# A PEER transformer kernel on one core: the weighted sum of V rows in four 64x64 tiles of the array, two picks at once

**Trace summary.** One profiled execution on the slowest core, in us unless ns is written; L12 is line 12 of the kernel. 1 busy time (PEld: TensorE's weight loads), 2 busy tenths in 40 slices (PEclk: granted clock), 3 DMA queues, 4 the chain that ended last, 5 costly groups with the idle time before them and its releaser, 6 DMA issues.

```text
span 2987.7 us, 22514 instructions
## 1 busy us (share of the span) xinstructions
PE 2377.0 (80%) x6625; PEld 1130.7 (38%) x6625; DVE 1672.9 (56%) x4029; ACT 680.6 (23%) x1598; POOL 1636.7 (55%) x1575
## 2 busy tenths in 40 slices
PE   4598895789878887888986787798783888887777
PEld 0145663345333333444432232344442444333222
DVE  1316535788765446677765444202647788674442
ACT  0014531122222222222222222203111222222222
POOL 0000003777777777777777777200105777777774
PEclk9899878899999999999998999997786999999999
DMA  9931014999999999999999999523016999999997
GB/s 369 384 116 58 1 43 151 380 404 406 403 392 398 409 409 378 386 404 388 396 383 406 409 409 409 196 84 115 0 37 246 383 407 392 386 382 409 409 409 279
DMA packets 289959, 928.14 MB, mean 311 GB/s; under 512 B 27206, under 2 KB 51798, under 8 KB 288934
## 3 DMA queue, kind: packets, MB, share of 16 engines
q0 software_dynamic: 225184, 823.20, 70.6%
q1 hardware_dynamic: 64656, 103.50, 9.8%
HBM read 925.46 MB, written 1.15 MB: 310 GB/s over the span
## 4 chain that ended last, share of the span: by engine, by line
PE 36%; POOL 26%; DMA 19%; issue 11%; DVE 6%; ACT 2%; SPq 0%; DVEq 0%; ACTq 0%; POOLq 0%
PE bank L719 15%; POOL work L1146 13%; POOL work L1155 13%; DMA work<-in_peer_u,work 8%; PE bank L506 7%; DMA work<-in_peer_v,work 7%; DMA wring<-in_ada_w 4%; PE bank L686 4%; PE bank L520 3%; PE bank L578 1%; PE bank L639 1%; PE bank L556 1%; PE bank L461 1%; DVE work L1585 1%; DVE work L1360 0%
## 5 line engine op out<-in xcount | busy, mean ns | idle before, releaser
L719 PE MATMUL bank<-work,diag 128*128 128x512 f32 x3072 | 1511.7, 637 | 430.7 <-ACT diag L1022 268.2
L1585 DVE CUSTOM_DVE_ANT_0 work<-work 128x1024 f32<-128x1024 f32 x768 | 936.8, 1225 | 676.5 <-DMA work<-in_peer_u,work 671.6
L719 PEld LDWEIGHTS bank<-work,diag 128*128 128x128 f32 x3072 | 586.1, 201 | 1257.5 <-issue 881.4
L1155 POOL DMA_INDIRECT work<-in_peer_v,work x768 | 807.1, 1051 | 251.3 <-issue 182.2
L1146 POOL DMA_INDIRECT work<-in_peer_u,work x768 | 800.5, 1042 | 234.2 <-issue 234.2
L1022 ACT ACTIVATE diag<-cst,mod_rows 128x128 f32<-128x128 f32 x768 | 291.9, 397 | 970.3 <-PE bank L719 744.3
L506 PE MATMUL bank<-wring,work 128*128 128x512 f32 (+1 forms) x544 | 215.9, 560 | 2.2 <-ACT work L861 2.2
L686 PE MATMUL bank<-wring,work 128*128 128x256 f32 x768 | 194.2, 411 | 4.2 <-ACT work L1004 2.3
L686 PEld LDWEIGHTS bank<-wring,work 128*128 128x128 f32 x768 | 162.5, 212 | 58.6 <-issue 35.5
L1102 POOL DMA_DIRECT2D mod_rows<-mod_dram x7 | 3.8, 550 | 326.9 <-PE bank L566 235.6
L506 PEld LDWEIGHTS bank<-wring,work 128*128 128x128 f32 x544 | 100.7, 196 | 116.9 <-issue 116.9
(11 more groups left out here) (185 smaller groups left out, 1688.7 us busy)
## 6 DMA issues: line engine op xcount, KB each, us to landing
wring<-in_ada_w SPq DMA_DIRECT2D x24, 2048.0 KB, 14.2
wring<-in_peer_wq SPq DMA_DIRECT2D x24, 1024.0 KB, 15.9
work<-in_peer_u,work POOLq DMA_INDIRECT x768, 7.4
work<-in_peer_v,work POOLq DMA_INDIRECT x768, 7.8
wring<-in_gla_w_in SPq DMA_DIRECT2D x6, 2048.0 KB, 8.0
mod_rows<-mod_dram POOLq DMA_DIRECT2D x7, 1024.0 KB, 5.4
wring<-in_attn_w_in SPq DMA_DIRECT2D x3, 2048.0 KB, 9.6
wring<-in_attn_w_out SPq DMA_DIRECT2D x2, 2048.0 KB, 7.8
```

The source lines that it names most:

```text
L719: mm = pe.matmul(bank[2 * s + half][:, :], diag[:, k % DIAGS, :], v_rows[:, n % RING, half * WBLK:(half + 1) * WBLK], start=first, stop=la ...
L1155: pool.indirect_dma_start(v_rows[:, n % RING, :], None, expert_v, bass.IndirectOffsetOnAxis(idx[:, g % KEPT, k:k + 1], 0)).then_inc(v_in[n ...
L1585: dve.tensor_tensor_reduce(u_rows[:, m % RING, :], u_rows[:, m % RING, :], ffn_in[:, tiles[i // PEER_HEADS], :], 1.0, 0.0, ALU.mult, ALU.a ...
```

**Starting point.**

| | before |
|---|---|
| median of the timed runs | 2975.69 us (2969.51 to 2990.3) |
| profiled execution, its own time | 2989.58 us |
| span of its profile | 2987.7 us |
| mean granted TensorE clock | 0.899 of full speed |
| TensorE matmul busy | 2377.0 us (80%) |
| VectorE busy | 1672.9 us (56%) |
| ScalarE busy | 680.6 us (23%) |
| GpSimd busy | 1636.7 us (55%) |
| DMA moved | 928.14 MB, mean 311 GB/s over the span |

**Reference program.**

```python
def peer_ffn(h, w_query, sub_keys, u, v):            # 8 heads, 16 picks, 16384 experts
    ...                                              # scores, two top-16, experts, gates
    def block(args):                                 # 128 tokens
        tb, eb, gb = args
        act = jax.nn.gelu(jnp.einsum('td,thkd->thk', tb, jnp.take(u, eb, axis=0)), approximate=False)
        return jnp.einsum('thk,thkd->td', gb * act, jnp.take(v, eb, axis=0))
    ...
for layer in range(2):
    ...                                              # adaln, mixer
    x_lat = x_lat + g2 * peer_ffn(f_lat, ...)
    if layer == 0:
        x_ctx = x_ctx + cg2 * peer_ffn(f_ctx, ...)
```

**Patch.** Two picks are combined at once. The even pick's V rows lie as before, token t on partition t. The odd pick's rows are gathered with a second index list whose two halves of 64 tokens are exchanged, so that tokens 64 to 127 lie on partitions 0 to 63. The diagonals become 128x64 (two 64x64 diagonals, one above the other, from a new constant), the ring of diagonals has eight instead of four slots, and the weights of odd picks are copied with exchanged halves. For each half of the 1024 columns TensorE does four 64x64 products, one in each tile of the array: those of partitions 0 to 63 go to one bank and those of partitions 64 to 127 to another. So a token tile needs four banks (two partial sums for each column half); both token tiles of a phase use the same four, with a wait on `y_free` between them, and `add_y` adds two banks for each column half. Ring slots are freed in twos.

```diff
--- before.py
+++ after.py
@@ -29,6 +29,7 @@
 MOD_DIM = SECTIONS * D
 COL_GROUP = 32
 GROUPS = P // COL_GROUP
+HALF = P // 2
 
 HEAD_DIM = 64
 GRID_W = 64
@@ -62,7 +63,7 @@
 QSLOTS = 4
 KEPT = 32
 RING = 8
-DIAGS = 4
+DIAGS = 8
 PROB_BUFS = 4
 GATE_BUFS = 6
 LOWEST = -3.0e38
@@ -79,7 +80,8 @@
 C_IOTA = 1152
 C_CHUNK = 1168
 C_FOLD = 1170
-C_COLS = 1172
+C_HALF = 1172
+C_COLS = 1236
 
 
 def shape_constants():
@@ -106,6 +108,7 @@
     c[:, C_IOTA:C_IOTA + TOPK] = np.arange(TOPK)
     c[:, C_CHUNK] = i < CHUNK
     c[:, C_CHUNK + 1] = i >= CHUNK
+    c[:, C_HALF:C_HALF + HALF] = i[:, None] % HALF == np.arange(HALF)[None, :]
     for cond in range(2):
         c[:, C_FOLD + cond] = i % COL_GROUP == cond
     return c
@@ -158,7 +161,7 @@
         cst = sb("cst", [P, C_COLS])
         work = sb("work", [P, 28672])
         stat = sb("stat", [P, 32])
-        diag = sb("diag", [P, DIAGS, P])
+        diag = sb("diag", [P, DIAGS, HALF])
         picks_u = sb("picks_u", [P, 80], U32)
         neg_best = sb("neg_best", [P, STEPS])
         bank = [es.enter_context(nc.psum_tensor(f"bank{i}", [P, WBLK], F32)) for i in range(8)]
@@ -213,6 +216,7 @@
             v = route[:, start:start + n]
             return v.rearrange("p (a b) -> p a b", a=dims[0]) if len(dims) == 2 else v
 
+        idx_odd = route_at(0, KEPT, TOPK // 2).bitcast(U32)
         best = at(11264, KEPT, TOPK)
         idx = at(11776, KEPT, TOPK).bitcast(U32)
         sums = route_at(768, TOPK * TOPK)
@@ -223,6 +227,7 @@
         act_gelu = route_at(1824, 2, TOPK)
         gate_num = route_at(1856, 2, TOPK)
         pick_weight = route_at(1888, 2, TOPK)
+        weight_odd = route_at(256, 2, TOPK // 2)
         gate_sum = route_at(1920, 2)
         top = route_at(1924, 2, TOPK)
         top_at = route_at(1956, 2, TOPK)
@@ -711,15 +716,22 @@
                 f, s, head = step_of(g)
                 n = g * TOPK + k
                 first, last = head + k == 0, (head, k) == (PEER_HEADS - 1, TOPK - 1)
-                if first and f:
-                    pe.wait_ge(y_free, 2 * (f - 1) + s + 1)
+                if first and f + s:
+                    pe.wait_ge(y_free, 2 * f + s)
                 pe.wait_ge(v_in[n % RING], 16 * (n // RING + 1))
                 pe.wait_ge(diag_ready, n + 1)
+                if k % 2 == 0:
+                    return
                 for half in range(2):
-                    mm = pe.matmul(bank[2 * s + half][:, :], diag[:, k % DIAGS, :],
-                                   v_rows[:, n % RING, half * WBLK:(half + 1) * WBLK],
-                                   start=first, stop=last, skip_group_check=True)
-                mm.then_inc(v_free, 1)
+                    cols = slice(half * WBLK, (half + 1) * WBLK)
+                    for m, swapped in ((n - 1, 0), (n, 1)):
+                        for r in range(2):
+                            at_in = slice(r * HALF, (r + 1) * HALF)
+                            c0 = (r ^ swapped) * HALF
+                            mm = pe.matmul(bank[2 * half + r][c0:c0 + HALF, :], diag[at_in, m % DIAGS, :],
+                                           v_rows[at_in, m % RING, cols], start=head + k == 1, stop=last,
+                                           tile_position=(r * HALF, c0), skip_group_check=True)
+                mm.then_inc(v_free, 2)
 
             def experts(f, prev, end):
 
@@ -1019,8 +1031,9 @@
                 n = g * TOPK + k
                 if n >= DIAGS:
                     act.wait_ge(v_free, n + 1 - DIAGS)
-                act.activation(diag[:, k % DIAGS, :], ident, ACT.Copy,
-                               scale=pick_weight[:, g % 2, k:k + 1]).then_inc(diag_ready, 1)
+                w = weight_odd[:, g % 2, k // 2:k // 2 + 1] if k % 2 else pick_weight[:, g % 2, k:k + 1]
+                act.activation(diag[:, n % DIAGS, :], cst[:, C_HALF:C_HALF + HALF], ACT.Copy,
+                               scale=w).then_inc(diag_ready, 1)
 
             def experts(f, prev, end):
 
@@ -1152,8 +1165,9 @@
                 n = g * TOPK + k
                 if n >= RING:
                     pool.wait_ge(v_free, n - RING + 1)
+                at_k = idx_odd[:, g % KEPT, k // 2:k // 2 + 1] if k % 2 else idx[:, g % KEPT, k:k + 1]
                 pool.indirect_dma_start(v_rows[:, n % RING, :], None, expert_v,
-                                        bass.IndirectOffsetOnAxis(idx[:, g % KEPT, k:k + 1], 0)
+                                        bass.IndirectOffsetOnAxis(at_k, 0)
                                         ).then_inc(v_in[n % RING], 16)
 
             def experts(f, prev, end):
@@ -1526,7 +1540,11 @@
                 link(dve.tensor_tensor(hot, hot, top_at.unsqueeze(1).to_broadcast([P, TOPK, 2, TOPK]), ALU.mult))
                 link(dve.tensor_reduce(best_pair[:, 0:TOPK], one_hot.rearrange("p (k j) -> p k j", k=TOPK), AX_X,
                                        ALU.add))
-                dve.tensor_copy(idx[:, step_at(f, s, head) % KEPT, :], best_pair[:, 0:TOPK]).then_inc(idx_ready, 1)
+                kept = step_at(f, s, head) % KEPT
+                odd = best_pair[:, 0:TOPK].rearrange("p (a b) -> p a b", b=2)[:, :, 1]
+                for r in range(2):
+                    dve.tensor_copy(idx_odd[r * HALF:(r + 1) * HALF, kept, :], odd[(1 - r) * HALF:(2 - r) * HALF, :])
+                dve.tensor_copy(idx[:, kept, :], best_pair[:, 0:TOPK]).then_inc(idx_ready, 1)
 
             def route_piece(n, f, s, head):
 
@@ -1545,8 +1563,13 @@
                 dve.wait_ge(gate_num_ready, g + 1)
                 link(dve.reciprocal(gate_sum[:, par:par + 1], gate_sum[:, par:par + 1]))
                 dve.wait_ge(gelu_ready, g + 1)
-                dve.scalar_tensor_tensor(pick_weight[:, par, :], act_gelu[:, par, :], gate_sum[:, par:par + 1],
-                                         gate_num[:, par, :], ALU.mult, ALU.mult).then_inc(weight_ready, 1)
+                link(dve.scalar_tensor_tensor(pick_weight[:, par, :], act_gelu[:, par, :], gate_sum[:, par:par + 1],
+                                              gate_num[:, par, :], ALU.mult, ALU.mult))
+                odd = pick_weight[:, par, :].rearrange("p (a b) -> p a b", b=2)[:, :, 1]
+                for r in range(2):
+                    ins = dve.tensor_copy(weight_odd[r * HALF:(r + 1) * HALF, par, :],
+                                          odd[(1 - r) * HALF:(2 - r) * HALF, :])
+                ins.then_inc(weight_ready, 1)
 
             def add_y(f, s):
 
@@ -1555,12 +1578,13 @@
                 dve.wait_ge(v_free, step_at(f, s, PEER_HEADS) * TOPK)
                 for half in range(2):
                     cols = slice(half * WBLK, (half + 1) * WBLK)
-                    b = bank[2 * s + half]
-                    link(dve.tensor_tensor(b[:, :], b[:, :], gate_rows[:, tile // LAT_TILES, cols], ALU.mult))
                     rows = xs[:, tile, cols]
-                    ins = dve.tensor_tensor(rows, rows, b[:, :], ALU.add)
-                    if half == 0:
-                        link(ins)
+                    for r in range(2):
+                        b = bank[2 * half + r]
+                        link(dve.tensor_tensor(b[:, :], b[:, :], gate_rows[:, tile // LAT_TILES, cols], ALU.mult))
+                        ins = dve.tensor_tensor(rows, rows, b[:, :], ALU.add)
+                        if half + r < 2:
+                            link(ins)
                 ins.then_inc(y_free, 1)
 
             def experts(f, prev, end):
```

**Forecast.** Transfers, topping out at 409 GB/s, were taken to bound the expert steps, with TensorE second. Gaining 40 to 45 us of a possible 52, a few us at phase ends, less small costs, gave 2976 - 43 = about 2933 us, range 2900 to 3050.

**Effect.** The kernel now needs 1.5% more time.

The changed kernel takes 3026.78 us (median of 4 runs, 3022.71 to 3031.82) against 2982.99 us before (4 runs): ratio 1.0152, 95% interval 1.0102 to 1.0201. It is slower by 1.5%, where 2933 us was forecast.

The account below looks back on a forecast made before the run.

Parts of the forecast that it names:

- The transfers hold the kernel: Expert steps: DMA engines at nine tenths or more in every full slice, rate topping out at 409 GB/s; TensorE second.
- about 2.6: Two POOL gathers of a pick plus issue waits, in us; some 41 us for 16 picks, against a 43 us step.
- POOL waits 41.1 us in 1000 us for TensorE, and that wait should nearly go: Ring of V rows in expert steps: TensorE work per step falls from 27.5 + 4.7 to about 14 + 5 us.
- the ends of phases, where only V rows are left, gain a few us: Two phase ends with only V rows left to gather: a gain of a few us.
- At 409 GB/s the slices would be 52 us shorter; I take 40 to 45 us: 26 full-flow slices averaging 398 GB/s would be 52 us shorter at 409; 40 to 45 us of it was counted.
- Two tiny copies ahead of the weights: Added copies, listed among the small things against the gain, with no time given.
- In fours at once they take 1.7 us: TensorE products of a pair of picks: sixteen of 512 columns, four at once, 1.7 us against 3.4 us for eight now.
- The wait for the shared banks is small: TensorE waiting for the addition of y, as both tiles share four banks: a small thing, no time given.
- The rival of tiles that overlap only in twos: TensorE, weight loads between: 45 us a step, about 3,080 us; slower by over 1% had chance 0.21 overall.

**Why the prediction was wrong.**

**The main cause.** The change was slower by 1.52% (1.0102 to 1.0201) because of the four small VectorE copies in each of the 48 steps that exchange the token halves of the odd picks' indices and weights. Put alone into the kernel before, with their results unused, they made it 1.43% slower (0.8 to 2.05%); taken out of the changed kernel, they left it at 1.0013 of before (0.9981 to 1.0044). Placed where no other engine waits for them they still cost 1.21% (0.65 to 1.76%), so it is not the later release. In the traces the added time stands in the gathers that GpSimd issues: one that begins while a VectorE dot product runs ends 0.8 us after that dot product, and lasts up to 2.0 us instead of 0.94 us. Such long gathers (over 1.2 us) rose from 217 to 271 in the changed kernel and to 295 with the copies alone, and only the steps with routing became longer (31 of them, 1369.0 to 1414.5 us), where VectorE has routing work between its dot products; 15 steps without routing stayed at 41 us each. The copies take 43 us on VectorE, and alone in the kernel before they added 41 us (36 us in the placement where no one waits); why the two are so close is not shown.

**"The transfers hold the kernel" — right at most in part.** The rate is 409 GB/s in the steps without routing, before and after. But there GpSimd issues two gathers of 512 KB in 0.94 + 0.30 + 1.02 + 0.30 = 2.56 us, which is the same 409 GB/s, so the ceiling alone does not say whether the DMA engines (their busy share is 1.03 there, so they are full) or the issuing engine sets it. In the routed steps the rate is lower because gathers are issued late. The rows of the kernel before had it: the two gathers of a pick and the gaps ahead of them are 1.035 + 0.340 + 1.012 + 0.305 = 2.69 us and not "about 2.6", sixteen of them 43 us, which is the whole step. Gathers and the gaps ahead of them filled 996 of the 1000 us, which is how an engine looks that is itself the limit.

**"POOL waits 41.1 us in 1000 us for TensorE, and that wait should nearly go" — the step that failed first.** The sum is of waits that each contain the 0.305 us standing ahead of every gather. Over the whole kernel 69.1 us were charged to TensorE in 181 waits; above the gap they come to 13.9 us, and after the change to 12.9 us. There was hardly anything to win. The forecast that the ends of phases, where only V rows are left, gain a few us did come true: the last sixteen V gathers of layer 0 took 21.5 us instead of 27.5 us, those of layer 1 21.6 instead of 23.6 us. Waits elsewhere took the place of these.

**"At 409 GB/s the slices would be 52 us shorter; I take 40 to 45 us" — failed with it.** The distance to the ceiling was put down to TensorE. It belonged to gathers lengthened by VectorE: 166.8 us above 0.94 us each before the change, 202.8 us after. Everything in the change but the copies moved the time by 0.13% (0.9981 to 1.0044 of before), where a gain of 40 to 45 us, 1.4%, was counted.

**"Two tiny copies ahead of the weights" are a small thing — failed, and it decided the sign.** Only the two for the weights were named, not the two for the indices (four a step, 192 in all), and none was priced. Their own time is 43 us of VectorE, which was 56% busy over the span but 83% in a stretch with routing (33.1 of 40 us), and about the same amount was added to the kernel: they move the dot products, and more gathers then begin early in one.

**"In fours at once they take 1.7 us" — right in mechanism.** Sixteen 64x64 products took 1.95 us at the full clock, with the pipeline's end in it. The Trainium skill says that different tiles can load weights and multiply in parallel ("TensorEngine Tiling (Array Packing)", section "Key Properties"), and the 1.95 us agree with this. The clock did fall, from 0.899 to 0.805 on average, and sixteen then took 3.69 us; but with filler products that brought it to 0.918 the kernel stayed at 1.0191 (1.0143 to 1.0238).

**The wait for the shared banks is small — right.** Alone in the kernel before it measured 0.9994 (0.9966 to 1.0023). The rival of tiles that overlap only in twos did not happen; the kernel became slower by another way. The measured 3026.78 us lie between the stated 2900 and 3050 us, but that is luck: no step of the forecast leads there. Not named was the cost of the pairs: alone, at TensorE's old pace, they made the kernel 0.73% slower (0.42 to 1.05%), with GpSimd's waits for TensorE above the gap up from 13.9 to 31.4 us.

**Still open.** That the faster products pay for the pairing in the changed kernel is argued from the small waits in its trace, not shown by a run. What makes pairs cost time at the old pace, the V slots or the diagonals freed in twos, was not separated, and no run shows what rate the DMA engines would reach if gathers were issued faster. Nor was it tried whether the same copies on ScalarE, or gathers placed out of step with the dot products, would bring the time below that of before.

**What to carry to other kernels.**

Where GpSimd issues gathers back to back, price every VectorE operation that is added between dot products with two inputs, however small: a gather that starts under one lasts until 0.8 us after it, and an engine at 56% busy on average can be the one that decides the time, by the stages in which it is at 83%. Before a wait is counted as winnable, take off what stands ahead of the same instruction anyway; here 55 of 69 us were that gap. Gaps between issues that hardly ever grow, with varying durations of the issuing instruction, point to the issuer as the limit, even where the DMA share is at its top.

**What the runs showed of the hardware.**

- An indirect gather of 128 rows of 4 KB takes GpSimd 0.94 us and 0.30 us of gap; begun in the first part of a two-input VectorE operation of 1.22 us it ended 0.81 us after it. Under VectorE operations with one input (46 gathers under a reduction of 512 elements) it stayed at 0.93 to 0.94 us. The mean over the gathers that began with the dot product about 0.2 us old was 1.81 us, about 0.6 us old 1.41 us, 1.0 us old 1.02 us (kernel before). The Trainium skill describes such blocking of descriptors for VectorE operations in a two-port mode, and the lock itself also for two SBUF inputs ("SBUF — State Buffer", section "SBUF: two separate sides"); the trace shows it for two inputs.
- Four 64x64 tiles in float32 ran together: sixteen instructions of 512 columns in 1.95 us, where twelve of 128x128 took 5.15 us.
- TensorE's granted clock fell from 0.899 to 0.805 when its busy time fell from 2377.0 to 1951.8 us, and rose to 0.918 with filler products; the kernel did not become faster by that (3041.01 us against 3026.78 us).
